# An encoder block on eight cores: DFT of x ahead of the pooled groups' projection, token-wise own norm, pooling beside the heads

## Chip, cores, metric

One Trainium2 chip, eight NeuronCores; each runs the same program on its own tokens. The time is device microseconds of the slowest core. Engines by the profile's names: PE (TensorE), ACT (ScalarE), DVE (VectorE), POOL (GpSimd), SP (the queue that issues nearly all DMAs).

## What is computed

Two sequences (2048 and 1024 tokens, width 1024) pass through one layer. Half of the projected width is mixed by a Fourier transform over tokens and channels (four heads), half by centred means over 2, 4, 8, 16 tokens (four groups); then an output projection, a SwiGLU feed-forward of width 2816 and a last norm, all in float32.

```python
h = rmsnorm(x, norm1_g); z = h @ w_in
f = jnp.fft.fftn(za, axes=(1, 3), norm='ortho').real          # za: heads, 4 x 128 columns of z
ya = jnp.einsum('bshc,hcd->bshd', f, w_fourier)
d = stack([centred_mean(zb[:, :, g], POOL_WINDOWS[g])]) - zb   # zb: groups, 4 x 128 columns of z
yb = jnp.einsum('bsgc,gcd->bsgd', d, w_pool) * pool_scale
x = x + concatenate([ya, yb], -1) @ w_out
h = rmsnorm(x, norm2_g)
x = x + (silu(h @ w_gate) * (h @ w_up)) @ w_down
return rmsnorm(x, normf_g)
```

## The kernel before

A core owns 384 tokens in six blocks of 64; for the pooling it also reads 8 more on both sides of each (480 columns, `xt`). For the Fourier part it needs its frequencies of whole sequences, so it reads all of x: 24 chunks of 128 tokens by 1024 (512 KB each), into a ring of 14 buffers. A chunk's DFT is eight products, one to each PSUM bank, against 130 columns of sines and cosines (`tab`), which DVE first scales by the chunk's norm; ACT makes the squares and the root for it. Products with weights are made three times from split operands: ACT rounds (`w_hi`), DVE takes the rest (`w_lo`), and PE adds hi*hi, hi*lo and lo*hi (L865 to L867). Weight tiles pass through four raw and four split buffers.

Every engine runs its instructions in the order written; semaphores tie them together. The order before: PE warms up on ones (L881), projects pooled groups 0 to 2 side by side over the eight k (first halves of their w_in tiles come first), multiplies the channel table with the Fourier weights (L898, banks 5 and 6), projects group 3, sums the own squares (L905), then runs the DFT (L919). During the DFT ACT copies the groups out of PSUM (`stage_zb`), DVE makes the 480-wide root for the own norm in four pieces, and POOL scales the groups (L467) and pools them (L449 to L460). Behind the DFT the spectra are split (`s_hi`, `s_lo`), and per head h come a projection (24 products) and a mix of the head before (6 products); ACT and DVE split z, the next weight tiles, and y. Then PE multiplies the pooled differences d by `w_pool`, and the output projection begins (`y_hi`, `y_lo`), followed by feed-forward and last norm.

In the heads ACT's order for head h is: round d of some groups (`D_BEFORE_HEAD`), round z of h, round weight tiles, stage and round y of head h-1. DVE takes the rests in the same order and makes y from six small steps (`turned`, `y_raw`). All waits are taken in that order.

Of the kernel before, what the change touches and what calls it, by code (L numbers as in the profile page):

```python
# [23 lines left out]
F32 = mybir.dt.float32  # L24
# [47 lines left out]
X_RAW = 14  # L72
X_OVER_XT = 3
BATCH = 2
BATCHES = CHUNKS // BATCH

# [12 lines left out]
Y_ORDER = (0, 1, 2, 4, 5, 6, 7, 3)  # L89

FIRST_ORDER = (7, 0, 1, 2, 5, 6, 4, 3)
# [7 lines left out]
D_BEFORE_HEAD = {0: (0, 1), 1: (2, 3)}  # L99
# [3 lines left out]
HALVED = 3  # L103
FIRST, SECOND = slice(0, D // 2), slice(D // 2, D)

W_BEFORE_CHUNK = {0: (3,)}
SPLIT_W_BEFORE = {0: (3,)}
SHARE_BEFORE_CHUNK = 12  # L110
SPLIT_W_AT_HEAD = {0: (6, 7, 8), 1: (9,), 2: (10,), 3: (11,)}
STAGE_ZB_AFTER_CHUNK = {0: (0, 1), 1: (2,), 3: (3,)}
OWN_VAR_AFTER, OWN_STD_AFTER, OWN_NORM_AFTER = 0, 1, (1, 2, 3, 4)
OWN_PIECE = WIDE // len(OWN_NORM_AFTER)

MIX_BEFORE_CHUNK, MIX_AFTER_BATCH = 0, 0


WARM_UP = 17
OWN_ON_GPSIMD, OWN_ADDED_ON_VECTOR = 3, 2  # L120
# [45 lines left out]
def encoder(nc, xt, xown, x, table, shares, gains, eye, chan, wf, wp, w_in, w_out, w_gate, w_up, w_down, out):  # L166
    with ExitStack() as ctx:
# [27 lines left out]
        sums = sb("sums", [P, CHUNKS])  # L195
        c_var, c_std, c_tmp, c_rstd = (sb(f"chunk_{n}", [P, CHUNKS]) for n in ("var", "std", "tmp", "rstd"))
# [41 lines left out]
        x_raw = [sb(f"x_raw{i}", [P, D]) for i in range(X_RAW - X_OVER_XT)]  # L238
        own_sq, own_sum = (sb(f"own_{n}", [P, WIDE]) for n in ("sq", "sum"))
# [3 lines left out]
        x_raw += [sb(f"x_raw{X_RAW - X_OVER_XT + i}", [P, D], at=xt_at + 4 * D * i) for i in range(X_OVER_XT)]  # L243
# [4 lines left out]
        s_hi = sb("s_hi", [P, KT, 2, PASSES, ROWS], F32R, at=front)  # L248
        s_lo = sb("s_lo", [P, KT, 2, PASSES, ROWS], F32R, at=front + size)
        assert front + 2 * size <= ring  # L250
        y_hi = sb("y_hi", [P, KT, OWN], F32R, at=ring)
        y_lo = sb("y_lo", [P, KT, OWN], F32R, at=ring + 4 * KT * OWN)
        z_at = ring + 8 * KT * OWN
# [6 lines left out]
        y_raw_at = turned_at + 2 * even(16 * ROWS)  # L260
        y_raw = [sb(f"y_raw{i}", [P, NB // 2, 2, B], at=y_raw_at + 4 * OWN * i) for i in range(2)]
        assert y_raw_at + 8 * OWN <= xt_at
# [41 lines left out]
        first_loaded = [sem(f"first_loaded{i}") for i in range(HALVED)]  # L304
        first_hi_done, first_ready = sem("first_hi_done"), sem("first_ready")
        eps_made = sem("eps_made")
# [24 lines left out]
        def source(i):  # L331

            if i < WOUT:
                return w_in[(i + HEADS) % KT]
            if i < GATE:
                return w_out[i - WOUT]
            if i < DOWN:
                return (w_gate, w_up)[(i - GATE) % 2][(i - GATE) // 2]
            d, p = divmod(i - DOWN, len(PIECES))
            return w_down[d][:, PIECES[p][0] * P:PIECES[p][1] * P]  # L340

        OWN_STEPS = 2 * OWN_ON_GPSIMD - 1 + OWN_ADDED_ON_VECTOR + 1

        with nc.Block() as block:
            @block.sync
            def _(sp):
# [9 lines left out]
                def load_first(i):  # L356
                    sp.dma_start(w_raw[i][:, FIRST], source(i)[:, FIRST]).then_inc(first_loaded[i], DMA)  # L357

                def load_second(i):
                    sp.dma_start(w_raw[i][:, SECOND], source(i)[:, SECOND]).then_inc(w_loaded[i], DMA)  # L360

                load_first(0)
                load_xt(0)
                load_first(1)
                load_first(2)
                load_xt(1)
                load_xt(2)
                load_second(0)
                load_xt(3)
                load_second(1)  # L370
                load_second(2)
                load_xt(4)
                for j in range(CHUNKS):
                    for i in W_BEFORE_CHUNK.get(j, ()):
                        load_w(i)
                    if j == MIX_BEFORE_CHUNK:
                        sp.dma_start(chan_sb[:, :, :], chan).then_inc(mix_loaded, DMA)
                        sp.dma_start(wf_sb[:, :], wf).then_inc(mix_loaded, DMA)
                    if j == SHARE_BEFORE_CHUNK:
                        sp.dma_start(share[:, :, :], shares).then_inc(share_loaded, DMA)  # L380
                    if j % BATCH == 0:
                        b = j // BATCH
                        sp.dma_start(tab[:, j:j + BATCH, :], table[b]).then_inc(tab_loaded[b], DMA)
                    if j == X_RAW - X_OVER_XT:
                        sp.wait_ge(own_sq_chain, OWN_STEPS)
                    if j >= X_RAW:
                        sp.wait_ge(chunk_used, j - X_RAW + 1)
                    sp.dma_start(x_raw[j % X_RAW][:, :], x[j * P:(j + 1) * P, :]).then_inc(x_loaded[j % X_RAW], DMA)
# [3 lines left out]
                sp.dma_start(eye_sb[:, :], eye).then_inc(eye_loaded, DMA)  # L392
# [15 lines left out]
            def _(pool):  # L408

                pool.wait_ge(xt_ready, KT - 2)  # L410
                for k in range(OWN_ON_GPSIMD):
                    into = own_sq if k else own_sum
                    if k:
                        pool.wait_ge(own_sq_chain, 2 * k - 1)
                    pool.tensor_tensor(into[:, :], xt_raw[:, k, :], xt_raw[:, k, :], ALU.mult).then_inc(own_sq_chain, 1)
                    if k:
                        pool.wait_ge(own_sq_chain, 2 * k)
                        pool.tensor_tensor(own_sum[:, :], own_sum[:, :], own_sq[:, :], ALU.add).then_inc(own_sq_chain, 1)
                for n, k in enumerate((KT - 1, OWN_ON_GPSIMD, OWN_ON_GPSIMD + 1)):
                    if k == KT - 1:  # L420
                        pool.wait_ge(own_squared, KT - OWN_ON_GPSIMD)
                    else:
                        pool.wait_ge(own_pairs, 1)
                    pool.wait_ge(own_sq_chain, 2 * OWN_ON_GPSIMD - 1 + n)
                    pool.tensor_tensor(own_sum[:, :], own_sum[:, :], xt_raw[:, k, :], ALU.add).then_inc(own_sq_chain, 1)
# [8 lines left out]
                def pool_group(g):  # L434
# [7 lines left out]
                    pool.wait_ge(zb_done, g + 1)  # L442
# [20 lines left out]
                pool.wait_ge(own_norm, 2 + 4 * len(OWN_NORM_AFTER))  # L463
                for g in range(GROUPS):
                    pool.wait_ge(zb_staged, g + 1)
                    values = zb[:, g, 0:GROUP_WIDE[g]].rearrange("p (b w) -> p b w", w=GROUP_WIDTH[g])
                    pool.tensor_tensor(values, values, with_halo(own_rstd[:, :], g), ALU.mult).then_inc(zb_done, 1)  # L467
                for g in range(GROUPS):
# [31 lines left out]
            def _(act):  # L500
# [20 lines left out]
                def root(b):  # L521
                    these = slice(BATCH * b, BATCH * (b + 1))
                    act.wait_ge(squares_done, BATCH * (b + 1))
                    act.activation(c_std[:, these], sums[:, these], ACT.Sqrt, scale=1.0 / D, bias=eps[:, :]).then_inc(std_ready, 1)

                def stage_zb(g):
                    act.wait_ge(w_used, g + 1)
# [566 lines left out]
```

## Time and profile before

| | us |
|---|---|
| median of three runs (lowest, highest) | 427.55 (426.33, 429.05) |
| the profiled execution | 426.46 |
| its span on the slowest core (cores 422.3 to 424.7) | 424.7 |
| PE busy in it | 412.1 |
| DVE, ACT, POOL busy in it | 224.1, 179.6, 89.7 |

The profile is of one execution, on its slowest core. Rows of a timeline give the start and the duration in us, the engine, the line, the operation, its output and inputs, how many instructions were merged, and in brackets the idle time before and what ended it. Consecutive matmuls overlap, so the pace is read from their starts, not from a duration.

### The profile page before, as it was taken

The numbers are of one execution on the slowest core, as the hardware profiler recorded it, in microseconds if no ns is written. First come the engines' busy times: TensorE is split into PE (matmuls) and PEld (weight loads), VectorE is DVE, ScalarE is ACT, GpSimd is POOL, SyncE is SP. The second block draws the span as 40 slices with busy tenths as digits, with TensorE's granted clock in tenths as the row PEclk, the third lists the DMA queues.
The fourth block names the chain that finished last, engine by engine and source line by source line (L and its number), as shares of the span: only waits on it lengthen the run. The fifth ranks groups of instructions, "written<-read, shape, count | busy, mean of one in ns | idle before, by whom it ended". The sixth has DMA issues, their size and how long they took to land.

```text
span 424.7 us, 6103 instructions; the slowest of 8 cores (422.3 to 424.7 us)
## 1 busy us (share of the span) xinstructions
PE 412.1 (97%) x2466; PEld 405.8 (96%) x2466; DVE 224.1 (53%) x342; ACT 179.6 (42%) x269; POOL 89.7 (21%) x90
## 2 busy tenths in 40 slices
PE   6899999999999999999999999999999999999994
PEld 6789998999999999999999999999999999999993
DVE  2687979797497565545354445444543332333303
ACT  3598666755343245343333333333332333232401
POOL 0360595000298011100100110011000011101211
PEclk9999999999999999999999999999999999999999
DMA  7999999573065234453444343434343444333003
GB/s 170 321 332 328 310 327 344 183 206 93 32 180 148 90 100 152 146 148 104 145 105 144 105 145 102 147 104 145 95 128 107 129 136 136 103 122 86 2 0 148
DMA packets 20331, 64.19 MB, mean 151 GB/s; under 512 B 2384, under 2 KB 4944, under 8 KB 20176
## 3 DMA queue, kind: packets, MB, share of 16 engines
q1 hardware_dynamic: 20160, 63.80, 49.5%
q8 instruction: 19, 0.31, 0.3%
q14 instruction: 8, 0.07, 0.1%
q10 hardware_dynamic: 144, 0.01, 0.0%
HBM read 62.23 MB, written 1.57 MB: 150 GB/s over the span
## 4 chain that ended last, share of the span: by engine, by line
PE 87%; DMA 7%; DVE 2%; SPq 1%; ACT 1%; issue 0%; POOL 0%; POOLq 0%; DVEq 0%; ACTq 0%
PE bank L865 27%; PE bank L866 27%; PE bank L867 27%; PE bank L919 5%; DMA x_raw<-in_x 4%; DMA xt_raw<-in_xt 3%; SPq L360 1%; SPq L354 1%; PE bank L898 0%; PE bank L1028 0%; DVE xt_lo L674 0%; DVE w_lo L669 0%; DVE n_lo L817 0%; SPq L357 0%; DVE tab L701 0%
## 5 line engine op out<-in xcount | busy, mean ns | idle before, releaser
L669 DVE TENSOR_TENSOR w_lo<-w_raw,w_hi 128x1024 fp32r<-128x1024 f32 (+1 forms) x81 | 99.3, 1229 | 134.5 <-ACT w_hi L508 134.5
L508 ACT ACTIVATE w_hi<-w_raw 128x1024 fp32r<-128x1024 f32 (+1 forms) x81 | 83.8, 1037 | 88.5 <-PE bank L867 87.7
L865 PE MATMUL bank<-n_hi,w_hi 128*128 128x384 f32 x352 | 119.3, 339 | 0.2 <-DVE n_lo L817 0.2
L867 PE MATMUL bank<-n_hi,w_lo 128*128 128x384 f32 x352 | 118.9, 338 | 0.0
L866 PE MATMUL bank<-n_lo,w_hi 128*128 128x384 f32 x352 | 118.9, 338 | 0.0
L865 PEld LDWEIGHTS bank<-n_hi,w_hi 128*128 128x128 f32 x352 | 66.1, 188 | 0.7 <-DVE n_lo L817 0.5
L866 PEld LDWEIGHTS bank<-n_lo,w_hi 128*128 128x128 f32 x352 | 66.1, 188 | 0.1
L867 PEld LDWEIGHTS bank<-n_hi,w_lo 128*128 128x128 f32 x352 | 66.1, 188 | 0.0
L867 PE MATMUL bank<-h_hi,w_lo 128*128 128x384 f32 x176 | 59.5, 338 | 0.0
L865 PE MATMUL bank<-h_hi,w_hi 128*128 128x384 f32 x176 | 59.5, 338 | 0.0
L866 PE MATMUL bank<-h_lo,w_hi 128*128 128x384 f32 x176 | 59.5, 338 | 0.0
L489 POOL TENSOR_TENSOR silu_r<-silu,rstd 128x384 f32<-128x384 f32 x22 | 22.3, 1015 | 161.0 <-ACT silu L642 161.0
L919 PEld LDWEIGHTS bank<-tab,x_raw 128*128 128x128 f32 x384 | 43.2, 191 | 1.8 <-DVE tab L701 1.4
L919 PE MATMUL bank<-tab,x_raw 128*128 128x130 f32 x384 | 43.6, 275 | 1.0 <-DVE tab L701 0.9
L865 PEld LDWEIGHTS bank<-h_hi,w_hi 128*128 128x128 f32 x176 | 33.0, 188 | 0.0
L866 PEld LDWEIGHTS bank<-h_lo,w_hi 128*128 128x128 f32 x176 | 33.0, 188 | 0.0
L867 PEld LDWEIGHTS bank<-h_hi,w_lo 128*128 128x128 f32 x176 | 33.0, 188 | 0.0
L518 ACT ACTIVATE junk<-x_raw 128x1024 bf16<-128x1024 f32 x24 | 25.3, 1054 | 8.9 <-DMA x_raw<-in_x 8.2
L476 POOL TENSOR_TENSOR sq<-res 128x384 f32<-128x384 f32 x13 | 15.9, 1227 | 60.3 <-DVE res L848 57.0
L642 ACT ACTIVATE silu<-gate_in 128x384 f32<-128x384 f32 x22 | 11.6, 526 | 40.4 <-DVE gate_in L831 40.4
L645 ACT ACTIVATE h_hi<-prod 128x384 fp32r<-128x384 f32 x22 | 11.6, 526 | 38.7 <-DVE prod L837 38.7
L865 PE MATMUL bank<-y_hi,w_hi 128*128 128x384 f32 x64 | 21.6, 338 | 0.0
(136 smaller groups left out, 466.2 us busy)
## 6 DMA issues: line engine op xcount, KB each, us to landing
x_raw<-in_x SPq DMA_DIRECT2D x24, 512.0 KB, 15.3
w_raw<-in_w_gate SPq DMA_DIRECT2D x22, 512.0 KB, 3.6
w_raw<-in_w_up SPq DMA_DIRECT2D x22, 512.0 KB, 3.6
w_raw<-in_w_down SPq DMA_DIRECT2D x16, 512.0 KB, 3.6
w_raw<-in_w_out SPq DMA_DIRECT2D x8, 512.0 KB, 5.9
w_raw<-in_w_down SPq DMA_DIRECT2D x8, 384.0 KB, 3.2
w_raw<-in_w_in SPq DMA_DIRECT2D x5, 512.0 KB, 15.2
tab<-in_table SPq DMA_DIRECT2D x12, 130.0 KB, 14.8
```

What stands on the lines that cost most here:

```text
L354: sp.dma_start(xt_raw[:, ks, :], xt[:, ks, :]).then_inc(xt_loaded[part], DMA)
L476: pool.tensor_tensor((sq if d else sq_sum)[:, :], res[:, d, :], res[:, d, :], ALU.mult).then_inc(sq_chain, 1)
L489: pool.tensor_tensor(silu_r[f % 2][:, :], silu[f % 2][:, :], rstd[:, :], ALU.mult).then_inc(silu_scaled, 1)
L508: act.activation(w_hi[i % SPLIT][:, 0:n], w_raw[i % RAW][:, 0:n], ACT.Copy).then_inc(w_hi_done, 1)
L518: act.activation(junk[:, :], x_raw[j % X_RAW][:, :], ACT.Square, accum_out=sums[:, j:j + 1]).then_inc(squares_done, 1)
L642: act.activation(silu[f % 2][:, :], gate_in[f % 2][:, :], ACT.Silu).then_inc(silu_done, 1)
L645: act.activation(h_hi[:, f, :], prod[f % 2][:, :], ACT.Copy).then_inc(h_hi_done, 1)
L669: dve.tensor_tensor(w_lo[i % SPLIT][:, 0:n], w_raw[i % RAW][:, 0:n], w_hi[i % SPLIT][:, 0:n].bitcast(F32), ALU.subtract).then_inc(w_ready, 1)
L865: pe.matmul(into, hi, m_hi, start=first, stop=False)
L866: pe.matmul(into, hi, m_lo, start=False, stop=False)
L867: return pe.matmul(into, lo, m_hi, start=False, stop=last)
L919: mm = pe.matmul(spectrum(f)[:, :, r, :], x_raw[j % X_RAW][:, f * P:(f + 1) * P], tab[:, j, :].rearrange("p (a t) -> p a t", a=2), start=f ...
```

## The change

SP issues all of x and its tables first, then the four w_in tiles of the groups, mixed with `xt`. PE runs the DFT right after the warm-up (20 instead of 17 matmuls), then projects the groups in the order 3, 2, 1, 0 into banks 0 to 3 (two side by side, then one after the other); each waits until that bank's spectrum is split. The own sum becomes four one-column products, so that the root is computed with tokens on partitions (120 x 4 in place of 128 x 480); four products with the unit matrix spread it over 480 columns again. ACT copies these factors, and DVE scales the groups straight from PSUM. POOL only adds the own squares (five additions; ACT squares all eight) and then pools, from the time the groups are scaled. The first and last two chunks have norms of their own (`UNITS`), the others by pairs. The ring of x is 11 buffers; s, y and z lie elsewhere. The last group's d is rounded behind all four heads, and PE makes the last mix ahead of that group's product.

```diff
-X_RAW = 14
+X_RAW = 11
+UNITS = ((0, 1), (1, 2)) + tuple((j, j + BATCH) for j in range(2, CHUNKS - 2, BATCH)) + ((CHUNKS - 2, CHUNKS - 1), (CHUNKS - 1, CHUNKS))
-Y_ORDER = (0, 1, 2, 4, 5, 6, 7, 3)
+Y_ORDER = (0, 1, 2, 7, 6, 5, 4, 3)
-D_BEFORE_HEAD = {0: (0, 1), 1: (2, 3)}
+ZB_GROUPS = (3, 2, 1, 0)
+ZB_TOGETHER = 2
+D_BEFORE_HEAD = {1: (3,), 2: (2,), 3: (1,)}
-WARM_UP = 17
+WARM_UP = 20
...
@@ SP @@
+                    sp.dma_start(x_raw[j % X_RAW][:, :], x[j * P:(j + 1) * P, :]).then_inc(x_loaded[j % X_RAW], DMA)
...
+                load_w(0)
+                load_xt(0)
+                load_xt(1)
+                load_w(1)
+                for part in range(2, len(XT_PARTS)):
+                    load_xt(part)
+                load_w(2)
+                load_w(3)
...
@@ POOL @@
+                for n, k in enumerate(range(1, OWN_STEPS + 1)):
...
+                    pool.tensor_tensor(own_sum[:, :], own_sum[:, :] if n else xt_raw[:, 0, :], xt_raw[:, k, :],
+                                       ALU.add).then_inc(own_sq_chain, 1)
...
-                    pool.tensor_tensor(values, values, with_halo(own_rstd[:, :], g), ALU.mult).then_inc(zb_done, 1)
-                for g in range(GROUPS):
+                for g in ZB_GROUPS:
                     pool_group(g)
...
@@ ACT @@
+                act.wait_ge(own_norm, 1)
+                act.activation(o_std[0:OWN_PART, :], o_var[0:OWN_PART, :], ACT.Sqrt).then_inc(own_norm, 1)
+                act.wait_ge(ab_made, 2)
+                for part in range(2):
+                    act.activation(ab_hi[:, part].rearrange("p h d -> p (h d)"), bank[5 + part][:, :], ACT.Copy).then_inc(ab_hi_done, 1)
+                act.wait_ge(own_spread, 1)
+                act.activation(own_rstd[:, :], bank[7][:, 0:WIDE], ACT.Copy).then_inc(own_norm, 1)
                 for i in range(GROUPS, GROUPS + 2):
                     round_w(i)
-                for f in range(KT):
-                    round_spectrum(f)
...
+                round_d(ZB_GROUPS[-1])
+                for n, g in enumerate(ZB_GROUPS):
+                    act.wait_ge(pooled, n + 1)
...
@@ DVE @@
+                dve.wait_ge(own_norm, 7)
+                for n, g in enumerate(ZB_GROUPS):
+                    dve.wait_ge(w_used, n + 1)
...
+                    dve.tensor_tensor(values, made, with_halo(own_rstd[:, :], g), ALU.mult).then_inc(zb_done, 1)
                 for i in range(GROUPS, GROUPS + 2):
                     rest_of_w(i)
...
@@ PE @@
+                for n in range(ZB_TOGETHER):
+                    pe.wait_ge(w_ready, n + 1)
+                    pe.wait_ge(s_ready, n + 1)
...
+                    if k == OWN_SUM_BEFORE:
+                        pe.wait_ge(s_ready, 5)
+                        pe.wait_ge(own_sq_chain, OWN_STEPS)
+                        for t in range(4):
+                            mm = pe.matmul(bank[4][0:OWN_PART, t:t + 1], own_sum[:, t * OWN_PART:(t + 1) * OWN_PART], ones[:, 0:1],
...
+                pe.wait_ge(own_norm, 6)
+                for t in range(4):
+                    mm = pe.matmul(bank[7][:, t * OWN_PART:(t + 1) * OWN_PART], o_rstd[0:OWN_PART, t:t + 1].broadcast_to([OWN_PART, P]),
...
                 def project_spectrum(h):
                     i = WIN + GROUPS + h
                     pe.wait_ge(w_ready, i + 1)
+                    pe.wait_ge(zb_done, h + 1)
...
+                    if n == GROUPS - 1:
+                        mix_head(HEADS - 1)
```

What stands on VectorE between the last table of the DFT and the third weight tile of the heads, before (`w_lo_57` and `w_lo_58` are the splits of w_in tiles 4 and 5, the first two heads):

```order
L701 TENSOR_TENSOR tab<-tab,chunk_rstd 128x260
L669 TENSOR_TENSOR w_lo_57<-w_raw_49,w_hi_53 128x1024
L669 TENSOR_TENSOR w_lo_58<-w_raw_50,w_hi_54 128x1024
L705 SCALAR_TENSOR_TENSOR s_lo<-bank,gain,s_hi 128x390 x8
L763 TENSOR_TENSOR wp_lo<-wp_raw,wp_hi 128x512
L767 TENSOR_TENSOR d_lo<-d_raw,d_hi 128x384 x2
L771 TENSOR_TENSOR z_lo_136<-bank,z_hi_134 128x390
```

And VectorE in the changed kernel, from the splits of the channel products on:

```order
L696 TENSOR_TENSOR ab_lo<-bank,ab_hi 128x512 x2
L703 TENSOR_TENSOR zb<-bank,own_rstd 128x480
L703 TENSOR_TENSOR zb<-bank,own_rstd 128x432
L703 TENSOR_TENSOR zb<-bank,own_rstd 128x408
L703 TENSOR_TENSOR zb<-bank,own_rstd 128x396
L621 TENSOR_TENSOR w_lo_57<-w_raw_49,w_hi_53 128x1024
L621 TENSOR_TENSOR w_lo_58<-w_raw_50,w_hi_54 128x1024
L707 TENSOR_TENSOR wp_lo<-wp_raw,wp_hi 128x512
L715 TENSOR_TENSOR z_lo_136<-bank,z_hi_134 128x390
```

The two tiles' splits moved from the DFT to behind the scaling of all four groups.

PE at the first head's projection, before (the last chunk's products on all banks, then the projection into bank 0):

```order
L919 MATMUL bank5<-tab_123,x_raw9_119 128x2x65
L919 MATMUL bank6<-tab_123,x_raw9_119 128x2x65
L919 MATMUL bank7<-tab_123,x_raw9_119 128x2x65
L865 MATMUL bank0<-s_hi_130,w_hi0_53 128x390 [waits s_ready,w_ready]
L866 MATMUL bank0<-s_lo_131,w_hi0_53 128x390
```

And PE there in the changed kernel (channel products, spreading of the own norm, projection):

```order
L876 MATMUL bank5<-wf_sb_92,chan_sb_91 128x512 [waits s_ready,mix_loaded]
L876 MATMUL bank6<-wf_sb_92,chan_sb_91 128x512
L880 MATMUL bank7<-eye_sb_65,own_token_rstd_74 128x120 [waits own_norm,eye_loaded]
L880 MATMUL bank7<-eye_sb_65,own_token_rstd_74 128x120 x3
L810 MATMUL bank0<-s_hi_130,w_hi0_53 128x390 [waits zb_done,w_ready]
L811 MATMUL bank0<-s_lo_131,w_hi0_53 128x390
```

The projection's neighbours are now the spreading products, and it waits for a scaled group besides its weight tile.

ScalarE from the second head's z to the third's, before (`z_hi_135` and `z_hi_134` are the z of heads 1 and 2):

```order
L600 ACTIVATE z_hi_135<-bank 128x390
L508 ACTIVATE w_hi_54<-w_raw_50 128x1024
L607 ACTIVATE mixed_138<-bank 128x195 x2
L612 ACTIVATE y_hi<-y_raw_142 128x384
L600 ACTIVATE z_hi_134<-bank 128x390
```

And ScalarE there in the changed kernel:

```order
L551 ACTIVATE z_hi_135<-bank 128x390
L473 ACTIVATE w_hi_54<-w_raw_50 128x1024
L558 ACTIVATE mixed_138<-bank 128x195 x2
L563 ACTIVATE y_hi<-y_raw_142 128x384
L545 ACTIVATE d_hi<-d_raw 128x384
L551 ACTIVATE z_hi_134<-bank 128x390
```

A rounding of d now stands between the first head's y and the third head's z.

## Rows read from the trace of the kernel before

**Rows 1.** The page's busy time of each engine: us, share, instructions.
```profile
PE 412.1 (97%) x2466; PEld 405.8 (96%) x2466; DVE 224.1 (53%) x342; ACT 179.6 (42%) x269; POOL 89.7 (21%) x90
```

**Rows 2.** Timeline of PE, landmarks: start us, us, engine, line, operation.
```profile
1.09 5.45 PE L881 MATMUL bank<-ones 128*128 128x128 f32 x34 [1.09 <-DVE ones L718]
7.99 0.45 PE L865 MATMUL bank<-xt_hi,w_hi 128*128 128x396 f32 x1 [1.44 <-DVE xt_lo L674]
...
22.18 0.45 PE L865 MATMUL bank<-xt_hi,w_hi 128*128 128x396 f32 x1
...
25.74 1.88 PE L898 MATMUL bank<-wf_sb,chan_sb 128*128 128x512 f32 x4
...
77.88 0.42 PE L865 MATMUL bank<-s_hi,w_hi 128*128 128x390 f32 x1
...
99.79 0.36 PE L865 MATMUL bank<-y_hi,w_hi 128*128 128x384 f32 x1
```

**Rows 3.** Loads: issue and first use, a late load, a window (engines' busy us, DMA).
```profile
0.74 0.38 SPq L357 DMA_DIRECT2D w_raw<-in_w_in  x1
...
5.71 0.63 ACT L538 ACTIVATE w_hi<-w_raw 128x512 fp32r<-128x512 f32 x1 [3.04 <-DMA w_raw<-in_w_in]
...
w_raw<-in_w_gate SPq DMA_DIRECT2D x22, 512.0 KB, 3.6
...
48.10:65.30 17.20, 17.17 (x154) 16.97 (x153) 14.09 (x27) 11.52 (x22) 16.42 (x21) 1.00 0.99 319
```

**Rows 4.** The page's costliest groups: the DFT (two records a product).
```profile
L919 PE MATMUL bank<-tab,x_raw 128*128 128x130 f32 x384 | 43.6, 275 | 1.0 <-DVE tab L701 0.9
```

**Rows 5.** Timeline: a chunk's squares, and the scaling of that pair's table.
```profile
36.10 1.06 ACT L518 ACTIVATE junk<-x_raw 128x1024 bf16<-128x1024 f32 x1
...
38.54 0.43 DVE L701 TENSOR_TENSOR tab<-tab,chunk_rstd 128x260 f32<-128x260 f32 x1
```

**Rows 6.** Timeline: copies out of PSUM, a weight split, the tail's small products.
```profile
28.58 1.07 ACT L581 ACTIVATE ab_hi<-bank 128x512 fp32r<-128x512 f32 x2
...
32.86 0.57 ACT L528 ACTIVATE zb<-bank 128x480 f32<-128x480 f32 x1 [0.60 <-PE bank L867]
...
33.67 0.66 DVE L751 TENSOR_SCALAR own_var<-bank 128x480 f32<-128x480 f32 x1 [1.15 <-PE bank L905]
...
88.74 1.22 DVE L669 TENSOR_TENSOR w_lo<-w_raw,w_hi 128x1024 fp32r<-128x1024 f32 x1
...
417.11 1.57 PE L1028 MATMUL bank<-eye_sb,token_rstd 128*128 128x128 f32 x12 [0.22 <-DVE token_rstd L685]
```

**Rows 7.** Timeline: VectorE and GpSimd at the same time; 112.34 is GpSimd alone.
```profile
49.02 1.03 DVE L685 SCALAR_TENSOR_TENSOR chunk_rstd<-chunk_rstd,chunk_tmp 128x2 f32<-128x2 f32 x1
...
112.34 0.83 POOL L476 TENSOR_TENSOR sq_sum<-res 128x384 f32<-128x384 f32 x1 [42.19 <-DVE res L814]
...
117.87 1.57 DVE L669 TENSOR_TENSOR w_lo<-w_raw,w_hi 128x1024 fp32r<-128x1024 f32 x1
...
118.50 1.63 POOL L476 TENSOR_TENSOR sq<-res 128x384 f32<-128x384 f32 x1
```

**Rows 8.** Timeline of GpSimd: first and last of the 22 pooling steps.
```profile
51.14 1.03 POOL L449 TENSOR_TENSOR window<-zb 128x390 f32<-128x390 f32 x1
...
69.16 1.00 POOL L460 TENSOR_TENSOR d_raw<-d_raw,zb 128x384 f32<-128x384 f32 x1
```

**Rows 9.** Timeline of ScalarE and VectorE in the heads.
```profile
91.19 0.52 ACT L612 ACTIVATE y_hi<-y_raw 128x384 fp32r<-128x384 f32 x1 [2.61 <-DVE y_raw L787]
...
92.22 0.56 DVE L771 TENSOR_TENSOR z_lo<-bank,z_hi 128x390 fp32r<-128x390 f32 x1
...
101.09 0.56 DVE L792 TENSOR_TENSOR y_lo<-y_raw,y_hi 128x384 fp32r<-128x384 f32 x1 [0.59 <-ACT y_hi L612]
```

**Rows 10.** Windows of core 0 at its end; the granted clock stands third from last.
```profile
415.00:416.00 1.00, 0.80 (x8) 0.60 (x6) 0.77 (x2) 0.17 (x1) 0.00 (x0) 1.00 0.00 0
...
418.00:419.00 1.00, 0.00 (x0) 0.00 (x0) 0.00 (x0) 0.00 (x0) 0.42 (x1) 0.90 1.01 409
```

## What was predicted

> **What bounds the kernel now.** I read the busy table first [rows 1]: TensorE (PE) is busy for 412.1 of 424.7 us, so only time in which PE does nothing useful can be won or lost. The PE timeline gives the landmarks [rows 2]: idle-filling matmuls on ones at 1.09, the first real product at 7.99, the two channel-table products at 25.74, the first head projection at 77.88, the first output product at 99.79. Behind 99.79 the change alters nothing that PE waits for. So the question is how late the landmarks 77.88 and 99.79 become.
>
> What feeds the front is DMA: between 48.1 and 65.3 us its engines are busy 0.99 of the time and move 319 GB/s [rows 3]. A chunk of x with its share of the tables is 512 + 65 KB, 0.591 MB, thus 1.85 us at that rate. PE needs 43.6 us for the 24 chunks, 1.82 us each [rows 4]. The two are nearly level, which makes the order of loads matter. Then I read how ScalarE, VectorE and GpSimd hand over in the heads, and where VectorE and GpSimd run at once [rows 5 to 9].
>
> **Step 1: the DFT at the front.** SP's queue now begins with x and tables. The first load of the kernel before was issued at 0.74 and used at 5.71, for 256 KB; a 512 KB load late in the kernel takes 3.6 us [rows 3]. So chunk 0 lands between 4.4 and 6.5 (5.71 plus 256 KB at 319 GB/s); I take 6.4, since the early row is the nearer one. A chunk's table is scaled 2.87 us after its square starts (36.10 to 38.97) [rows 5]; a single chunk scales half the columns, so PE starts at about 9.2, against 7.99. Chunk 21 lands at 6.4 + 21 x 1.85 = 45.3 and closes the last pair, whose table is ready at 48.2; four chunks of 1.82 follow: the DFT ends at E = 55.5. Paced by PE alone from 9.2 it would end at 52.8; with the early landing too, at 50.8. The ring of 11 buffers (before: 14) holds some eight chunks more than PE lags, so I cost the smaller ring at nothing; if PE lagged by over ten chunks, each load would wait for PE. The page "HBM Reference" of the Trainium skill (in the block at its top) gives about 358 GB/s for each core of a pair, which is above the 319 of the row; by it a chunk would take 1.65 us, PE would set the pace, and E would be 52.8, the sum 2.7 us lower.
>
> **Step 2: pooled groups behind the DFT.** The loads of w_in and xt now queue behind all of x and land between about 51 and 62. Rounding the second weight tile on ScalarE and VectorE stands behind two spectra and a part of xt; I take 1.0 us of PE wait (0 to 2). Eighteen products take 3.56 us (22.18 to 25.74), 0.198 each [rows 2], so the 96 products take 19.0; 0.2 more for the 480-wide group. The own sum is now four one-column matmuls, priced by the six small ones of the tail (1.57 [rows 6]): 1.05. GpSimd's additions are ready before: ScalarE's eight squares end at about 69, two additions of at most 1.6 (a GpSimd square under contention [rows 7]) stand behind them, and PE comes at about 74; if they were later, PE would wait by as much. The two channel products cost 1.8 [rows 2]. So these end at A = 55.5 + 1.0 + 19.2 + 1.05 + 1.8 = 78.55.
>
> **Step 3: the own norm in PE's way.** The tiny root chain (120x4) ends while PE does the rest of its group. But then four spreading matmuls run (1.05, ended at 79.6), and PE stands at the first projection until bank 0 is free and w_in tile 4 is split. ScalarE: two channel copies 1.07, copy of the factors 0.57; VectorE: zb 0.66 (as its read of a bank of 480) [rows 6], with hops A + 2.5 = 81.05, which I call Z; three more zb, about 1.7; then w_lo, 1.22 [rows 6], and up to 0.9 of waiting for GpSimd (below), 0.4 taken: 84.4. The order rows on VectorE show that w_lo stands behind all four zb. In the kernel before this tile is split while the DFT runs, at no cost. First projection 84.4 against 77.88: **+6.5 us**, of which 4.8 are one idle stretch. Ends: E at 50.8 and no wait in step 2 give +0.8; E at 57 with 2 us of wait gives +9.
>
> **Step 4: pooling beside the heads.** Of 22 pooling steps on GpSimd the first began at 51.14 and the last ended at 70.16, 19.0 us [rows 8], hidden under the DFT. Now they begin at Z, and VectorE's splitting runs at the same time. What that does is seen in the residual stage: a w_lo of 1.22 takes 1.57 when GpSimd runs, a GpSimd square of 0.83 takes 1.63, and even a 128x2 step of VectorE took 1.03 while GpSimd worked [rows 6, 7]. The two take turns, an operation each. The page "SBUF — State Buffer" of the Trainium skill (Who interferes with whom) says that a VectorE instruction with two SBUF inputs and a GpSimd instruction that reads SBUF exclude each other for a whole instruction; the rows agree for w_lo, and no row shows it for the small steps that make y. By the page these would be blocked too, as I assume from the 128x2 row; were they not, the sum would be some 3 us lower.
>
> So I add up turns. GpSimd alone needs about 16 us (19.0 less the small VectorE steps among them, about 20 of 0.15). Between Z and the first head's y VectorE wants six w_lo (1.1 each in turn), one weight split for pooling 0.55, one d_lo 0.45, six small steps 1.35, one y_lo 0.45: 9.4. Together 25.4, with hardly a gap: GpSimd ends at about Z + 25, and the first y_raw comes at Z + 22 to 23. ScalarE waits for y_raw before it rounds y, in a fixed order (91.19 shows that wait, 2.61 us) [rows 9], and z of head 2 stands behind it. With y_hi, y_lo and one d between, its z_lo starts at Z + 24.6 to 25.6; PE wants it behind head 3, four projections after 84.4, at about Z + 22. From there the chain is that of before: start of z_lo of head 2 to end of y_lo of head 2, 92.22 to 101.65, 9.4 us [rows 9]. The last d is rounded only behind that y in ScalarE's order (0.5 later), then PE needs 0.55. The first output product comes at Z + 35.1 to 36.1, thus 31.8 to 32.8 behind the first projection, against 99.79 - 77.88 = 21.9 [rows 2]: **+10.4 us** (9.9 to 10.9). If turns cost nothing, only the place of the last d counts: y_lo of head 2 ended 101.65 - 77.88 = 23.8 behind the projection, and 0.5 + 0.55 later is 24.9: +3.0.
>
> **Step 5: the clock.** On core 0 the last matmul ends before 416 and the granted clock falls to half (1.2 GHz) before 419 [rows 10], so an idle stretch of 4.8 us brings the lower level, and so do the waits in the heads. The 34 warm-up records took 5.45 us where 34 records of the DFT take 3.86 [rows 2, 4], so coming back costs 1.6. Behind the norm this is covered, since VectorE and GpSimd set the pace there; before the output products it is not: **+1.6 us** (0 to 4).
>
> Cost at nothing: three more warm-up matmuls (PE waits for x until 9.2 anyway; past that each would cost 0.32); zb on VectorE from PSUM in place of GpSimd (counted in step 3); the layout, which only has to hold live data.
>
> **The sum.** 6.5 + 10.4 + 1.6 = +18.5. The profiled execution took 426.46 (span 424.7 and 1.8 around it), 1.1 under the median of the three runs; on it the sum is **445 us**.
>
> **The rivals.**
> - *Turns cost little*: GpSimd works while VectorE itself waits for ScalarE or PE, and the heads lose only 3.0. For it: such pauses exist (PE's z comes once per 4.3 us). Against: the residual stage [rows 7]. 426.5 + 6.5 + 3.0 = 436, with the clock 437.6.
> - *Not slower: the front pays for it.* Place: DMA to PE from 0 to 77.88. If x comes faster than PE eats it, as from 4.4 us on, E is 50.8 and the first projection moves by +0.8. For it: in the kernel before the 72 products at 0.198 are 14.3 us of the 17.75 from 7.99 to 25.74, so 3.5 us of waits are there to be won; against: 319 GB/s, and the 4.8 us of step 3 stay. It decides only if E is under 51.5 and the heads stay at their floor: 426.5 + 0.8 + 3.0 = 430.
> - *The clock stays low.* If PE's sparse work in the heads never brings back 2.4 GHz, the four projections take 8.6 instead of 4.3 each and become the bound; heads +15 and 3 for the output products: 451. For it: four waits in a row. Against: each projection is 4.3 us of dense work.
>
> **Chances.** The forecast 0.62, turns cheap 0.18, not slower 0.09, clock low 0.09, else 0.02. For the range I go from the cheap turns with some of the front won, 434, to the low clock, 452. Faster or slower by 1% is about what a measurement can tell from no change: faster 0.04, within 1% 0.08, slower 0.88.
>
> **What would show it.** First DFT matmul at 9 to 9.5; DFT end at 54 to 57; an idle PE of 4 to 5.5 us just before the first projection, released by w_lo; w_lo at 1.5 us or more and y steps of 0.5 and more in the heads; PE waiting on z_lo and d_lo for 8 to 11 us; the half clock in these stretches. Wrong if the first projection stands before 79, or the output products come within 25 us of it.

## The result, and the profile after

The changed kernel takes 443.6 us (median of six runs) against 427.2, where 445 was predicted: 1.038 of the time before, with an interval of 1.036 to 1.040. It was profiled in an execution of 443.76 us, with a span of 442.0 us on its slowest core (before: 424.7). Some executions ran at a low granted clock on one or both dies, in stretches that no edit touches; ratios and spans below leave them out, so a ratio times 427.2 stands for the time.

The busy row of the page [rows 1] has become:

```profile
PE 417.3 (94%) x2486; PEld 411.2 (93%) x2486; DVE 212.8 (48%) x343; ACT 178.8 (40%) x268; POOL 87.8 (20%) x83
```

The landmarks on the timeline of PE that answer to [rows 2]; a release in brackets is the idle time ahead of a row and what ended it:

```profile
9.61 3.98 PE L832 MATMUL bank<-tab,x_raw 128*128 128x130 f32 x32 [0.85 <-DVE tab L653]
16.50 34.09 PE L832 MATMUL bank<-tab,x_raw 128*128 128x130 f32 x288 [2.91 <-DVE tab L653]
51.01 7.42 PE L832 MATMUL bank<-tab,x_raw 128*128 128x130 f32 x64 [0.43 <-DVE tab L653]
58.25 0.45 PE L810 MATMUL bank<-xt_hi,w_hi 128*128 128x480 f32 x1
...
79.55 1.88 PE L876 MATMUL bank<-wf_sb,chan_sb 128*128 128x512 f32 x4
81.27 1.05 PE L880 MATMUL bank<-eye_sb,own_token_rstd 120*128 120x120 f32 x8
87.24 0.69 PE L810 MATMUL bank<-s_hi,w_hi 128*128 128x390 f32 x1 [4.92 <-DVE w_lo L621]
...
110.01 0.36 PE L810 MATMUL bank<-z_hi,ab_hi 128*128 128x196 f32 x1 [1.60 <-DVE z_lo L715]
113.96 0.44 PE L810 MATMUL bank<-d_hi,wp_hi 128*128 128x384 f32 x1 [1.97 <-DVE d_lo L711]
118.73 0.69 PE L810 MATMUL bank<-d_hi,wp_hi 128*128 128x384 f32 x1 [3.33 <-DVE d_lo L711]
...
119.85 0.52 PE L810 MATMUL bank<-y_hi,w_hi 128*128 128x384 f32 x1
```

With the landmarks of before [rows 2] this splits the 17.3 us between the two spans:

| stretch | before | after | difference | predicted |
|---|---|---|---|---|
| start to first head projection | 77.88 | 87.24 | +9.4 | +6.5 |
| from there to the first output product | 21.91 | 32.61 | +10.7 | +10.4 |
| from there to the end of the span | 324.91 | 322.15 | -2.8 | +1.6 |

So the sum came close to the forecast (18.5), but two of its terms are off by +2.9 and -4.4; that these offset each other is luck. The third row is the odd one: the prediction held that nothing there changes but the clock. The answer stands in the page's costliest groups, first of the kernel before, then of the changed one (between the bars: busy us, and the mean ns of one):

```profile
L865 PE MATMUL bank<-n_hi,w_hi 128*128 128x384 f32 x352 | 119.3, 339 | 0.2 <-DVE n_lo L817 0.2
L867 PE MATMUL bank<-n_hi,w_lo 128*128 128x384 f32 x352 | 118.9, 338 | 0.0
```

```profile
L810 PE MATMUL bank<-n_hi,w_hi 128*128 128x384 f32 x352 | 118.0, 335 | 0.3 <-DVE n_lo L762 0.3
L812 PE MATMUL bank<-n_hi,w_lo 128*128 128x384 f32 x352 | 117.6, 334 | 0.0
```

Consecutive products overlap, so the pace is read from their starts: from the first product on n to the last on h (1,584 products of 384 columns) it is 279.7 us on every core before and 275.6 on every core after, 176.6 and 174.0 ns each.

The timeline of VectorE and GpSimd in the heads shows the turns [rows 7 to 9]:

```profile
83.30 2.13 DVE L703 TENSOR_TENSOR zb<-bank,own_rstd 128x480 f32<-128x480 f32 x4
85.35 3.71 DVE L621 TENSOR_TENSOR w_lo<-w_raw,w_hi 128x1024 fp32r<-128x1024 f32 x2
...
94.77 0.56 DVE L715 TENSOR_TENSOR z_lo<-bank,z_hi 128x390 fp32r<-128x390 f32 x1 [4.28 <-ACT z_hi L551]
95.72 4.87 DVE L621 TENSOR_TENSOR w_lo<-w_raw,w_hi 128x1024 fp32r<-128x1024 f32 x3 [0.39 <-ACT w_hi L473]
...
101.64 0.55 DVE L715 TENSOR_TENSOR z_lo<-bank,z_hi 128x390 fp32r<-128x390 f32 x1
...
104.74 0.91 DVE L730 TENSOR_TENSOR y_raw<-turned 128x128 f32<-128x128 f32 x1
...
109.40 0.55 DVE L715 TENSOR_TENSOR z_lo<-bank,z_hi 128x390 fp32r<-128x390 f32 x1
...
111.53 0.29 DVE L730 TENSOR_TENSOR y_raw<-turned 128x128 f32<-128x128 f32 x1
```

```profile
84.09 0.98 POOL L419 TENSOR_TENSOR window<-zb 128x474 f32<-128x474 f32 x1 [8.92 <-DVE zb L703]
...
107.65 0.94 POOL L430 TENSOR_TENSOR d_raw<-d_raw,zb 128x384 f32<-128x384 f32 x1
```

GpSimd works from 84.1 to 108.6, 24.5 us where it took 19.0 [rows 8]. While it does, a w_lo takes 1.6 us instead of 1.22 and a y_raw step 0.91; behind 108.6 the same step takes 0.29. But z_lo, which reads one bank and one SBUF tile, takes 0.55 throughout.

Windows of core 6: behind the idle of 4.92 and behind that of 3.33 the granted clock (third from last) is at half (1.2 GHz):

```profile
84.00:86.00 2.00, 0.00 (x0) 0.00 (x0) 2.00 (x4) 1.42 (x2) 1.83 (x2) 0.94 0.00 0
...
88.00:90.00 2.00, 2.00 (x7) 2.00 (x7) 2.00 (x2) 0.00 (x0) 1.89 (x1) 0.50 0.76 252
...
92.00:94.00 2.00, 2.00 (x11) 2.00 (x10) 0.00 (x0) 0.00 (x0) 1.92 (x3) 0.85 0.19 76
...
120.00:122.00 2.00, 2.00 (x8) 2.00 (x7) 1.51 (x6) 1.03 (x3) 0.00 (x0) 0.50 0.00 0
...
124.00:126.00 2.00, 2.00 (x14) 2.00 (x13) 0.00 (x0) 0.00 (x0) 0.00 (x0) 1.00 0.00 0
```

### The profile page after: what moved, and what is told of

It is laid out like the page before. It is cut to its first block, busy times and chain, and to the rows that moved or that the text cites. A ratio compares the mean times of both kernels' runs of the same rounds, so it can differ in the third digit from the quotient of the medians.

```text
span 442.0 us, 6147 instructions; the slowest of 8 cores (439.0 to 442.0 us)
## 1 busy us (share of the span) xinstructions
PE 417.3 (94%) x2486; PEld 411.2 (93%) x2486; DVE 212.8 (48%) x343; ACT 178.8 (40%) x268; POOL 87.8 (20%) x83
## 4 chain that ended last, share of the span: by engine, by line
PE 82%; DVE 7%; DMA 5%; ACT 3%; issue 1%; SPq 1%; POOL 0%; POOLq 0%; ACTq 0%; DVEq 0%
PE bank L810 25%; PE bank L811 25%; PE bank L812 25%; PE bank L832 5%; DMA x_raw<-in_x 5%; DVE w_lo L621 3%; ACT w_hi L473 1%; ACT junk L483 1%; DVE turned L723 0%; DVE y_raw L731 0%; DVE d_lo L711 0%; DVE zb L703 0%; DVE y_raw L730 0%; DVE y_lo L736 0%; PE bank L876 0%
## 5 line engine op out<-in xcount | busy, mean ns | idle before, releaser
L621 DVE TENSOR_TENSOR w_lo<-w_raw,w_hi 128x1024 fp32r<-128x1024 f32 (+1 forms) x84 | 105.2, 1255 | 129.1 <-ACT w_hi L473 129.1
L473 ACT ACTIVATE w_hi<-w_raw 128x1024 fp32r<-128x1024 f32 (+1 forms) x84 | 86.8, 1037 | 87.5 <-PE bank L812 87.4
L810 PE MATMUL bank<-n_hi,w_hi 128*128 128x384 f32 x352 | 118.0, 335 | 0.3 <-DVE n_lo L762 0.3
L812 PE MATMUL bank<-n_hi,w_lo 128*128 128x384 f32 x352 | 117.6, 334 | 0.0
L811 PE MATMUL bank<-n_lo,w_hi 128*128 128x384 f32 x352 | 117.6, 334 | 0.0
L832 PE MATMUL bank<-tab,x_raw 128*128 128x130 f32 x384 | 45.5, 282 | 4.2 <-DVE tab L653 4.2
L832 PEld LDWEIGHTS bank<-tab,x_raw 128*128 128x128 f32 x384 | 44.8, 197 | 4.8 <-DVE tab L653 4.8
L483 ACT ACTIVATE junk<-x_raw 128x1024 bf16<-128x1024 f32 x24 | 25.3, 1055 | 17.9 <-DMA x_raw<-in_x 17.7
(132 smaller groups left out, 460.1 us busy)
```

The source lines that it names most:

```text
L473: act.activation(w_hi[i % SPLIT][:, 0:n], w_raw[i % RAW][:, 0:n], ACT.Copy).then_inc(w_hi_done, 1)
L483: act.activation(junk[:, :], x_raw[j % X_RAW][:, :], ACT.Square, accum_out=sums[:, j:j + 1]).then_inc(squares_done, 1)
L621: dve.tensor_tensor(w_lo[i % SPLIT][:, 0:n], w_raw[i % RAW][:, 0:n], w_hi[i % SPLIT][:, 0:n].bitcast(F32), ALU.subtract).then_inc(w_ready, 1)
L810: pe.matmul(into, hi, m_hi, start=first, stop=False)
L811: pe.matmul(into, hi, m_lo, start=False, stop=False)
L812: return pe.matmul(into, lo, m_hi, start=False, stop=last)
```

## The experiments

The theory to test: the pooling, moved beside the heads, makes VectorE and GpSimd take turns there; the own norm's end stands in the way of the first projection; the rest is clock. Below, "heads" is the time from first projection to first output product: 21.9 us before; after, 32.6 to 32.8 on five cores and 31.7 on three. On these three the first projection takes 5.7 to 6.3 us, on the five 6.5 to 7.2, since the half clock lasts longer there.

### GpSimd writes but does not read

```diff
-  step(pool.tensor_tensor(sums_of[:, :, 0:n], have[:, :, 0:n], have[:, :, have_width:have_width + n], ALU.add))
+  step(pool.memset(filled[:, :], 0.5))     # 960 columns over both window tiles; the other steps alike
```

> The changed kernel with GpSimd's pooling left out of the computation: each of its steps beside the heads is a memset of 960 columns (it writes SBUF and reads nothing), as many steps in the same chain of waits. Theory A, that VectorE and GpSimd take turns because both read SBUF: the weight splits (w_lo) of VectorE between 84 and 108 go back from 1.6 to 1.2 us, y_raw from 0.2 to 0.9 down to 0.3, and the first output product stands 25 to 27 us behind the first projection in place of 32.6, so 443.6 becomes 436 to 438. Rival B, that it is the late start of GpSimd's own chain and the order of ScalarE that sets the end, whatever GpSimd does: durations of VectorE go back or not, but the output products stay 31 to 33 behind, and the time is 442 to 444. In both the idle stretch of about 4.9 us ahead of the first projection stays, perhaps 0.3 to 0.9 shorter by A.

Measured: 1.0248 (1.0194 to 1.0303), 438.1 us. The heads take 26.5 to 28.3 us, on one core alone within the 25 to 27 of A. On VectorE and GpSimd of the profiled core, the groups by line from 88 to 112, and the first memsets:

```profile
L621 DVE TENSOR_TENSOR w_lo<-w_raw,w_hi 128x1024 fp32r<-128x1024 f32 x6 | 7.2, 1222 | 1.1 <-ACT w_hi L473 1.1
...
L730 DVE TENSOR_TENSOR y_raw<-turned 128x128 f32<-128x128 f32 x3 | 0.9, 292 | 0.1
```

```profile
82.32 3.77 POOL L420 MEMSET filled<- 128x960 f32 x4 [8.91 <-DVE zb L703]
```

GpSimd works through its chain in steps of 0.9 us, 22 us in all, while every VectorE operation runs at its undisturbed time. So it is the reading that blocks, as A says; without it the heads are shorter by 3.4 to 6.1 us core by core, 4.8 on average. This is the rule of the Trainium skill's page "SBUF — State Buffer" (Who interferes with whom): two SBUF inputs on VectorE exclude GpSimd's reads, not its writes. The trace agrees, 1.6 against 1.22 us for w_lo, and shows it also for the small steps that make y (0.91 against 0.29), which the prediction had only assumed. The 4.6 to 6.4 us by which these heads are still longer than before I put down to the place of the last d (predicted at 3.0) and the half clock behind the norm's idle; neither share has been measured by itself here, and the first has no run of its own.

### The pooling alone, moved in the kernel before

```diff
+  pool.wait_ge(s_ready, KT)
-  for g in range(GROUPS):
+  for g in ZB_GROUPS:          # 3, 2, 1, 0; d, pooled products and Y_ORDER follow, as in the changed kernel
       pool_group(g)
```

> The kernel before with one part of the change alone: GpSimd starts its pooling only when the spectrum is split (about 78 us in place of 51), groups in the order 3, 2, 1, 0, with the places of the changed kernel for the splits of d, the pooled products and their share in the output products. Theory A (turns of VectorE and GpSimd): the first projection stays at 77.9, the first output product moves from 99.8 to 109 to 112, and the time from 427.2 to 436 to 440, with 1.6 of it the half clock at the output products. Rival B (turns cost little, only the place of the last d counts): +3, 430 to 431. If A holds at about +11, the other 5 to 6 us of the change lie ahead of the first projection.

Measured: 1.0286 (1.0246 to 1.0326), 439.6 us, at the upper end of A. GpSimd and PE of the slowest core:

```profile
80.29 1.35 POOL L450 TENSOR_TENSOR window<-zb 128x474 f32<-128x474 f32 x1 [29.14 <-DVE s_lo L708]
```

```profile
105.78 0.69 PE L869 MATMUL bank<-d_hi,wp_hi 128*128 128x384 f32 x1 [4.47 <-DVE d_lo L770]
...
111.33 0.52 PE L869 MATMUL bank<-y_hi,w_hi 128*128 128x384 f32 x1
```

The first projection stays (73.5 to 76.7 over the cores, before: 75.0 to 77.9), the heads take 34.7 us. So this one part, by itself, costs 12.5 us, where the whole change costs 16.5; the parts do not simply add up, since the whole also loses 9.4 us ahead of the heads and wins some 4 behind them.

### Splitting w_in ahead of the norm

```diff
   for f in range(5, KT):
       round_spectrum(f)
+  for i in range(GROUPS, GROUPS + 2):
+      round_w(i)                # and rest_of_w likewise on VectorE; both taken out behind zb
   act.wait_ge(own_norm, 1)
```

> The changed kernel with w_in tiles 4 and 5 split ahead of the own norm on ScalarE and VectorE (behind the last spectra), and not behind the pooled groups' scaling. Theory A: the first projection waits only for zb of the first group, about 84 in place of 87.2; the idle stretch of PE falls from 4.9 to about 2. But the heads are paced by VectorE and GpSimd from the start of pooling on (83.9 in both), so only the two splits and their turns (2.4 to 3.3 us) are won at the output products: 440 to 441.5. Rival B, costs simply add: 3.2 less idle, and no half clock in head 0 (2.7), so 437 to 438. Rival C: nothing is won, because ScalarE's splits now delay the copies of the norm: 443 to 444.

Measured: 1.0291 (1.0236 to 1.0346), 439.6 us; the profiled execution took 440.1.

```profile
83.90 0.42 PE L810 MATMUL bank<-s_hi,w_hi 128*128 128x390 f32 x1 [1.78 <-DVE zb L705]
```

From the end of the DFT to the first projection it is 25.8 us instead of 29.0. Head 0 runs at full clock on two cores only, the slowest among them (projection 4.4 us); on the other six it takes 5.9. Yet the heads take 32.5 to 32.7 on all eight, so here PE does not set their pace, and nearly all of the 1.5 us of half clock is covered. GpSimd's chain is no shorter (24.4 us); what is gone is the two splits from VectorE's order behind zb (3.71 us with their turns). That is A, with the gain (3.8) a little above its 2.4 to 3.3; B, which adds a saved half clock, falls.

### Keeping PE busy through the idle stretch

```diff
   mm.then_inc(own_spread, 1)
+  for _ in range(20):
+      pe.matmul(bank[4][:, 0:P], ones[:, :], ones[:, :], start=True, stop=True)
```

> The changed kernel with 20 matmuls on ones behind the four spreading matmuls, into a bank that is free, so that PE is busy for some 3 of the 4.9 us of the idle stretch ahead of the first projection. Theory A (as in the prediction: the half clock in head 0 is covered, since VectorE and GpSimd set the pace there): the projection of head 0 takes 4.3 in place of 7.0 us, but the output products move by less than 0.7, and the time stays at 443 to 444. Rival B (it is paid): the output products come 2 to 2.7 us earlier, 441 to 441.6.

Measured: 1.0332 (1.0297 to 1.0367), 441.7 us.

```profile
80.91 4.64 PE L885 MATMUL bank<-ones 128*128 128x128 f32 x40
86.00 0.45 PE L811 MATMUL bank<-s_hi,w_hi 128*128 128x390 f32 x1 [0.45 <-DVE w_lo L622]
...
117.23 0.52 PE L811 MATMUL bank<-y_hi,w_hi 128*128 128x384 f32 x1
```

The heads take 31.2 us on all eight cores. On core 6 the half clock cost head 0 2.4 us (6.8 in place of 4.4), and 1.4 of these reached the output products; on the three cores where it cost 1.4 to 1.9, only 0.5 did. Neither theory is met: it is covered in part.

### Scaling the first six chunks one by one

```diff
-UNITS = ((0, 1), (1, 2)) + tuple((j, j + BATCH) for j in range(2, CHUNKS - 2, BATCH)) + ...
+UNITS = tuple((j, j + 1) for j in range(6)) + tuple((j, j + BATCH) for j in range(6, CHUNKS - 2, BATCH)) + ...
```

> The changed kernel with the tables of the first six chunks scaled one by one, where before only the first two and the last two are. Both theories: the wait of 2.9 us of PE at 13.6 (for the first pair) shrinks to under 1, and the half clock between 18 and 22 goes away. Theory A, the loads of x set the end of the DFT (the last pairs are scaled when their chunk lands, about 51): the DFT still takes 48 to 48.7 us from first product to end, with a longer wait later, and the time stays at 443 to 444. Rival B, the early wait and the low clock are paid: 45 to 46.5 us, and 441 to 442.

This run (458.7 us) says nothing on the time. Again:

> The same kernel as e6_single_chunks, timed again, because there the granted clock was low in stretches that no edit touches. Theory A, the loads of x set the end of the DFT: it takes 48 to 49 us from first product to end as in the changed kernel (48.6), the wait only moves to later pairs, and the time stays at 443 to 444. Rival B, the early wait of 2.9 us and the half clock behind it are paid: 45 to 46.5 us, and 441 to 442.

```profile
9.58 2.05 PE L832 MATMUL bank<-tab,x_raw 128*128 128x130 f32 x16 [1.90 <-DVE tab L653]
12.08 9.54 PE L832 MATMUL bank<-tab,x_raw 128*128 128x130 f32 x80 [0.45 <-DVE tab L653]
24.73 34.09 PE L832 MATMUL bank<-tab,x_raw 128*128 128x130 f32 x288 [3.10 <-DVE tab L653]
```

Its profiled execution took 444.9 us. The wait of 2.9 us at 13.6 has become one of 3.1 at 21.6, ahead of the first pair, and the DFT ends at 58.6 (56.1 to 60.2 over the eight cores, after: 56.5 to 58.3). The ratio, 1.0428 (1.0395 to 1.0462), is if anything above that of the changed kernel, where PE has caught up by 51.0 and waits 0.43 us for a table again. So A: PE's early wait and the half clock behind it are hidden, because the loads of x set the end.

### The own norm in its old, wide form

```diff
-  mm = pe.matmul(bank[4][0:OWN_PART, t:t + 1], own_sum[:, t * OWN_PART:(t + 1) * OWN_PART], ones[:, 0:1], ...)
+  pe.matmul(bank[4][:, 0:WIDE], ones[:, :], own_sum[:, :], start=True, stop=True)   # the norm on 128 x 480
```

> The changed kernel with its own norm undone to the form of the kernel before: the sum over ones as one 480-wide product, and variance, root and refined reciprocal on 128 x 480 numbers in place of 120 x 4, without the four spreading products and the copy of the factors. Theory A, it is in the way of the first projection: the reciprocal takes 3.6 us, its three refining steps 1.1 each (as the four 120-wide pieces did in the kernel before), so zb starts about 3 us later, the idle of PE grows from 4.9 to 8 to 9.5, and the time to 446 to 447. Rival B, it doesn't matter: ScalarE's channel copies stand there anyway, within 1 us of 443.6.

> The same kernel as e7_wide_norm, timed again for the same reason. Its idle stretch ahead of the first projection was 7.7 us in place of 4.9, with 30.9 us from the end of the DFT to the first projection in place of 29.0. Theory A: the 1.9 us are paid in full, since pooling and heads start later by as much: 445 to 446. Rival B: the heads take them up, 443 to 444.

Neither run gives a time to compare (464.2 and 460.1 us); the stretches are read on cores 0 to 5 of the second. VectorE and PE of core 0:

```profile
78.60 3.15 DVE L629 RECIPROCAL own_tmp<-own_std 128x480 f32<-128x480 f32 x1 [0.67 <-ACT own_std L532]
81.78 0.66 DVE L631 SCALAR_TENSOR_TENSOR own_rstd<-own_tmp 128x480 f32<-128x480 f32 x1
```

```profile
88.88 0.69 PE L807 MATMUL bank<-s_hi,w_hi 128*128 128x390 f32 x1 [7.73 <-DVE w_lo L619]
```

From the end of the DFT to the first projection it is 30.9 us instead of 29.0. The heads take 31.7 us on four of the six cores and 32.6 on two, the same two values as after. From the end of the DFT to the end of the span it is 384.6 to 384.8 on the four, against 382.1 to 382.6 after with such heads, and 386.0 to 386.3 on the two, against 383.5 to 384.1: 2.0 us more on the average of the cores. So in the stretches the 1.9 us are paid in full (A of the second text), and the heads do not take them up; the worth of the new form in the time has not been measured.

### The place of the tiles

The changed kernel has four small tiles more (own_token_var and its kin, 4 x 32 bytes) behind sums, so everything allocated from there on stands 128 bytes higher. That alone, in the kernel before:

```diff
   sums = sb("sums", [P, CHUNKS])
+  pad = sb("pad", [P, 32])
-  own_sq, own_sum = (sb(f"own_{n}", [P, WIDE]) for n in ("sq", "sum"))
+  own_sq = sb("own_sq", [P, WIDE], at=own_rstd_at)      # makes the room
+  own_sum = sb("own_sum", [P, WIDE])
+  rest = sb("rest", [P, WIDE - 32])
```

> The kernel before with its SBUF tiles laid out differently and nothing else: 128 bytes a partition are put in behind sums, so that all tiles from there on (xt, spectra, y, h, n, and the small tiles of the feed-forward stage) stand 128 bytes higher, as they do in the changed kernel; room is made by letting own_sq share the place of own_rstd, which is written later. In the two profiles a 384-column product of the feed-forward stage comes every 176.8 ns before and every 173.3 ns after, 4.1 us over the stage. Theory A, the place of the tiles does it: the stretch from the first n product to the last h product falls from 279.7 to 275.6, with the output products some 4.7 us less, and the time from 427.2 to 422 to 423.5. Rival B, something else in the change does it (the order of loads, the program's own length): 279.7 stays, and 427.2.

Measured: 0.9888 (0.9845 to 0.9932), 422.9 us, below both kernels. The stretch of 1,584 products takes 275.6 us on all eight cores, and the one from the first output product to the end of the span 320.6 instead of 325.4 (core 0).

```profile
L869 PE MATMUL bank<-n_hi,w_hi 128*128 128x384 f32 x352 | 118.0, 335 | 0.3 <-DVE n_lo L821 0.3
L871 PE MATMUL bank<-n_hi,w_lo 128*128 128x384 f32 x352 | 117.6, 334 | 0.0
```

Then the same bytes just ahead of xt_hi (`pad` stands ahead of `front = place[0]`). Of the tiles of the feed-forward stage only n and h, which TensorE reads as its moving operand, and y_out move by it; in the heads some tiles of VectorE and ScalarE (`mixed`, `turned`, `y_raw`) move as well:

> As e9_before_pad_all, but the 128 bytes are put in just ahead of xt_hi, so that only the tiles that TensorE reads as its moving operand (and y_out) move, and the tiles of VectorE, ScalarE and GpSimd stay. Theory A1, it is where the moving operand stands: again 275.6 for the stretch of the feed-forward stage. Theory A2, it is where the other engines' tiles stand: 279.7, as in the kernel before.

One run, 422.4 us: the stretch takes 275.6 us on all eight cores. So in this stage it is the place of the moving operands (A1). The reverse, 224 words ahead of xt_hi in the changed kernel:

> The changed kernel with 896 bytes put in ahead of xt_hi, so that its moving operands stand again at a multiple of 1024 bytes, as in the kernel before. If the place of the tiles gave the changed kernel 4 us or more, they are lost here: 279.7 us from the first n product to the last h product in place of 275.6, and 447.5 to 448.5. If it is only good for the kernel before, it stays at 443 to 444.

Measured: 1.0497 (1.0462 to 1.0533); two executions took 447.4 and 448.2 us, and the stretch 279.7 to 279.8 on all cores.

```profile
L811 PE MATMUL bank<-n_hi,w_hi 128*128 128x384 f32 x352 | 119.3, 339 | 0.2 <-DVE n_lo L763 0.2
L813 PE MATMUL bank<-n_hi,w_lo 128*128 128x384 f32 x352 | 118.9, 338 | 0.0
```

So the changed kernel owes about 4 us to 128 bytes. Last, half of them:

> As e10_before_pad_front, but with 64 bytes in place of 128 ahead of xt_hi. The weight tiles stand at 128 past a multiple of 1024 in all kernels. Theory A, what is slow is a moving tile that begins at a multiple of 512: 64 bytes are as good as 128, 275.6 to 276 us in the stretch of the feed-forward stage. Theory B, what is fast is a moving tile that stands as the weight tile does (128 past a multiple of 512): with 64 it is again 279 to 280, or lies between.

One run, 427.1 us: 277.7 us on three cores and 280.7 on five, where it is 279.7 without any bytes. A falls; B's words cover it, but why cores differ with 64 bytes is open, and so is the mechanism.

## Why the prediction was right, and where it was wrong

**Step 1, the DFT, was mis-sized by 2.8 us.** The term that failed is the end E = 55.5; it is 58.25. The tail was as worked out: 2.92 us from chunk 21's square to its table, 7.24 for the last four chunks. But that square starts at 48.09, not 45.3: chunk 0's started at 6.82, 0.4 late, and from there a chunk came every (48.09 - 6.82) / 21 = 1.97 us, not 1.85, which makes the other 2.4. The rate of the loads is the smaller part of this. Four of the windows of core 6 (GB/s last):

```profile
2.00:6.00 4.00, 4.00 (x21) 4.00 (x21) 0.00 (x0) 0.67 (x2) 0.00 (x0) 1.00 0.82 215
6.00:10.00 4.00, 3.15 (x22) 2.96 (x22) 1.15 (x7) 2.65 (x6) 0.00 (x0) 1.00 0.94 267
18.00:22.00 4.00, 4.00 (x25) 4.00 (x25) 1.74 (x9) 3.08 (x8) 0.00 (x0) 0.63 1.04 364
46.00:50.00 4.00, 4.00 (x39) 4.00 (x38) 0.82 (x4) 2.07 (x6) 0.00 (x0) 1.00 0.94 330
```

The stream starts slowly, but from 6 to 50 us the windows average 315 GB/s, against the 319 that I had taken from one late window; that makes 0.5 us over the 21 chunks. The other 1.9 are bytes that the sum left out: between the landings of chunk 0 and chunk 21 (6.7 to 48.1 us) 13.0 MB were moved, where 21 chunks with their tables are 12.4, since loads issued later (the next chunks, then w_in) move beside the one that is waited for. The 358 GB/s of the Trainium skill's page "HBM Reference" (Specifications (TRN2)) would have put E at 52.8, further off. I also did not foresee PE's wait for the first pair, 2.9 us, and the half clock behind it; that these are hidden is what the single chunks showed.

**Step 2 held**: two waits of 0.22 and 0.54 us against 1.0, and the channel products end at 81.3, 2.7 late as the DFT was. **Step 3 held** in size: 4.92 us of idle released by w_lo against 4.8, and the first projection at 87.24 is again late by step 1's miss. Splitting that tile early takes 3.1 of it away.

**Step 4 had the right total for reasons that were partly wrong.** The heads grew by 10.7 against 10.4 (by 9.8 on the three cores whose clock came back sooner). Counted from Z = 84.1, GpSimd ended at Z + 24.5 (25 worked out), z_lo of head 2 started at Z + 25.3 (24.6 to 25.6), and the first output product came at Z + 35.8 (35.1 to 36.1). But 7.4 us of my sum were turns, and taking the turns away gives back 4.8 on average; 1.4 are the half clock in head 0, which step 5 called covered since VectorE and GpSimd set the pace there. They do so from the first z on; until then VectorE stood idle for 4.28 us, waiting for the z of that slow projection.

**Step 5, the clock at the output products, held**: from the first output product to the end, the changed kernel takes 322.2 us and the kernel before with the same place of its tiles 320.6, so 1.6, as predicted (1.5 on the average of the cores).

**The layout, costed at nothing, was the largest miss**: in the kernel before, 128 bytes alone shorten the way from the first output product to the end by 4.3 to 4.9 us core by core, 4.1 of them in the feed-forward stage, and the changed kernel without them takes 447 to 448. I took the words on layout in the change for the front alone and never asked which tiles behind it move too. This miss and that of step 1 offset each other; that the total came within 1.4 us of 445 is owed to that.

**The rivals.** *Turns cost little* gave 437.6, near what the kernel takes when GpSimd reads nothing (438.1), though the misses of step 1 and of the layout stand in that time too; with real pooling it does not hold. *The front pays for it* needed E under 51.5; it is 58.25. *The clock stays low* did not come: it is back at full before 94 and at 124. Of the signs, three missed: the first DFT product (9.61, not 9 to 9.5), the end of the DFT (58.25, not 54 to 57), and PE's waits on z_lo and d_lo (6.9 us in all, not 8 to 11).

## What to carry to other kernels

Moving work to an idle engine beside a busy one is not free when the two hold each other up: here a w_lo went from 1.22 to 1.6 us beside GpSimd's reads, and stayed at 1.22 beside its writes. So look at the inputs of both, not at their busy shares. When the landing of a load is costed, the bytes that move beside it count as well as the rate: here they made 1.9 us of the miss, the rate 0.5. And when a change shifts an allocation, compare the duration of a product that nothing else touches: here 128 bytes were worth 1% of the kernel.

## What was not expected of the hardware

A 384-column product on TensorE takes 176.6 ns when its moving tiles begin at multiples of 512 bytes, and 174.0 when they begin 128 bytes further, in three kernels of the first kind (before, late pooling, 896 bytes ahead) and seven of the second, on all eight cores of each; with 64 bytes it was 175.3 on three cores and 177.2 on five (277.7 and 280.7 us over 1,584). In the 390-column projections no such difference shows (their slices of 1,560 bytes begin at another place for every k): in the last two heads a product comes every 0.179 us in the kernel before with late pooling and every 0.180 in the changed one with early splits.
